# A mixture-of-experts stage in an order made on the chip, with quiet experts taken in fours

**Trace summary.** How to read it: one execution, slowest core, us unless ns; L and a number is a source line. 1 busy time by engine, 2 the same in 40 slices (tenths; PEclk the granted TensorE clock), 3 DMA queues, 4 the chain that set the end, 5 groups by cost and what they waited for, 6 DMA issues and landing times.

```text
span 1707.5 us, 18177 instructions
## 1 busy us (share of the span) xinstructions
PE 1460.0 (86%) x6234; PEld 817.1 (48%) x6234; DVE 881.9 (52%) x2004; ACT 319.7 (19%) x639; POOL 501.0 (29%) x540
## 2 busy tenths in 40 slices
PE   7999989999999999989999998493949493949376
PEld 6876646344444444348865778441414141414122
DVE  3987125232232323246125369998493939481854
ACT  3123313101111101030134011421212121221010
POOL 3000000000000000000000025777767767767673
PEclk9999999999999999999999999797879797969799
DMA  9729593999999999975220229999999999999996
GB/s 314 262 99 376 190 368 147 428 427 428 428 429 429 428 428 428 427 280 197 99 99 1 87 83 401 408 409 409 410 409 409 409 407 409 409 393 409 410 396 265
DMA packets 135278, 565.40 MB, mean 331 GB/s; under 512 B 11497, under 2 KB 17430, under 8 KB 122732
## 3 DMA queue, kind: packets, MB, share of 16 engines
q1 hardware_dynamic: 60588, 295.66, 43.3%
q0 software_dynamic: 74416, 268.84, 39.8%
q10 hardware_dynamic: 208, 0.09, 0.0%
HBM read 563.49 MB, written 1.06 MB: 331 GB/s over the span
## 4 chain that ended last, share of the span: by engine, by line
PE 75%; DMA 11%; issue 7%; DVE 4%; POOL 3%; ACT 1%; SPq 0%; DVEq 0%; ACTq 0%; POOLq 0%
PE psum L409 55%; PE psum L1016 17%; DMA ring<-in_peer_v_dram,attnT 3%; DMA ring<-in_peer_u_dram,attnT 3%; POOL ring L1162 2%; DMA ring<-in_ada_w_dram 2%; DMA dft<-in_peer_v_dram,attnT 1%; DVE scratch L2117 1%; DMA tok<-in_peer_v_dram,attnT 1%; DMA ring<-in_w_in_dram 1%; PE psum L417 0%; PE psum L760 0%; PE psum L766 0%; DVE ring L1961 0%; DVE ring L1963 0%
## 5 line engine op out<-in xcount | busy, mean ns | idle before, releaser
L1016 PE MATMUL psum<-ring,arena 128*128 128x512 f32 x772 | 354.5, 616 | 168.6 <-DMA ring<-in_peer_v_dram,attnT 168.6
L409 PE MATMUL psum<-ring,arena 128*64 128x512 f32 (+1 forms) x1552 | 343.8, 595 | 1.4 <-DVE arena L1822 1.4
L2117 DVE CUSTOM_DVE_ANT_0 scratch<-ring,psum 128x1024 f32<-128x1024 f32 x216 | 260.1, 1220 | 157.8 <-DMA ring<-in_peer_u_dram,attnT 150.1
L1016 PEld LDWEIGHTS psum<-ring,arena 128*128 128x128 f32 x772 | 149.6, 197 | 370.9 <-issue 230.1
L1162 POOL DMA_INDIRECT dft<-in_peer_u_dram,attnT x10 | 9.5, 949 | 1001.6 <-DVE attnT L2087 997.4
L409 PE MATMUL psum<-actT,ring 128*128 128x256 f32 (+1 forms) x1424 | 259.1, 344 | 7.6 <-issue 3.9
L409 PEld LDWEIGHTS psum<-actT,ring 128*128 128x128 f32 x1424 | 232.0, 192 | 34.9 <-issue 11.7
L1162 POOL DMA_INDIRECT ring<-in_peer_v_dram,attnT x218 | 209.4, 960 | 71.9 <-issue 59.9
L1162 POOL DMA_INDIRECT ring<-in_peer_u_dram,attnT x216 | 204.0, 944 | 84.1 <-issue 47.8
L409 PEld LDWEIGHTS psum<-ring,arena 128*64 128x64 f32 (+1 forms) x1552 | 110.6, 137 | 219.1 <-issue 205.7
L1439 ACT ACTIVATE arena<-ident,attnT 128x128 f32<-128x128 f32 x226 | 85.6, 398 | 273.9 <-PE psum L1016 271.7
(11 more groups left out here) (390 smaller groups left out, 1419.1 us busy)
## 6 DMA issues: line engine op xcount, KB each, us to landing
ring<-in_w_gate_dram SPq DMA_DIRECT2D x32, 2048.0 KB, 12.1
ring<-in_w_up_dram SPq DMA_DIRECT2D x32, 2048.0 KB, 16.6
ring<-in_w_down_dram SPq DMA_DIRECT2D x32, 2048.0 KB, 14.3
ring<-in_w_in_dram SPq DMA_DIRECT2D x15, 2048.0 KB, 15.6
ring<-in_ada_w_dram SPq DMA_DIRECT2D x12, 2048.0 KB, 11.5
ring<-in_w_out_dram SPq DMA_DIRECT2D x4, 2048.0 KB, 8.1
ring<-in_peer_wq_dram SPq DMA_DIRECT2D x4, 2048.0 KB, 12.8
ring<-in_w_attn_out_dram SPq DMA_DIRECT2D x2, 2048.0 KB, 8.2
```

The costliest lines, as they stand in the source:

```text
L409: return nc.tensor.matmul(o, lhsT, rhs, start=(k == 0), stop=(k == n - 1))
L1016: last = nc.tensor.matmul(psum[:, 4 + 2 * t + n, :], diag[:, i, :], rowbufs[b][:, n * 512:(n + 1) * 512], start=first, stop=final)
L2117: V.tensor_tensor_reduce(dotjunk[:, i % junk, :], rowbufs[b], x, 1.0, 0.0, ALU.mult, ALU.add, dots[:, t, k:k + 1]).then_inc(ev("dotted"), 1)
```

**Timings so far.**

| What | Value |
|---|---|
| Time, median of 3 runs | 1711.62 us |
| Profiled execution, its time / its span | 1709.35 us / 1707.5 us |
| TensorE matmul busy, whole span | 1460.0 us (86%) |
| VectorE busy, whole span | 881.9 us (52%) |
| Chain that ended last | TensorE 75%, DMA 11% |
| First gate product of the expert stage starts at | 275.36 us |
| One pair of experts, start to start (chain pieces at 700.81 and 729.96 us) | 29.15 us |
| Last TensorE piece of the expert stage | 729.96 us, 12.00 us long |
| From 350 to 496 us: TensorE busy, granted clock, DMA share, GB/s | 145.95 of 146.00 us, 1.00, 1.01, 429 |
| From 1130 to 1160 us (table rows): DMA share, GB/s | 1.03, 409 |

**Task.**

```python
def hierarchical_moe(xn, w_group, b_group, w_expert, b_expert, w_gate, w_up, w_down):
    ...
    weights = p_group[:, None] * jax.nn.softmax(top_val, axis=-1)
    expert_id = (g_sel[:, None] * EXPERTS_PER_GROUP + top_idx.astype(jnp.int32)).reshape(-1)
    ...
    def run_block(args):
        tok, wt, e = args
        xb = xt[tok]
        hmid = jax.nn.silu(xb @ w_gate[e]) * (xb @ w_up[e])       # (., 1024) @ (1024, 512), twice
        return (hmid @ w_down[e]) * wt[:, None].astype(xb.dtype)  # (., 512) @ (512, 1024)
    ...
    out = jnp.zeros((t, d), xn.dtype).at[slot_token].add(ys.reshape(-1, d))

def peer(h, wq, keys1, keys2, u_tab, v_tab):
    ...
        eidx = jnp.take_along_axis(cidx, pos, axis=-1)
        g = jax.nn.softmax(best, axis=-1)
        a = jnp.einsum('chkd,cd->chk', u_tab[eidx], xc)
        wgt = (jax.nn.gelu(a.astype(jnp.float32)) * g).astype(xc.dtype)
        return jnp.einsum('chk,chkd->cd', wgt, v_tab[eidx])
```

**Change tried.** Four experts (0 to 3) keep their places as the first two pairs. The others are sorted on the chip by how many tokens they have: extra blocks of experts with over 64 tokens and then experts with over 32 tokens ("hot") come next, in pairs as before; all the rest follow in fours with 32 slots each (`both_narrow`). For a four, rows are gathered once, the gate, up and down products are made for two experts and then for the other two, and the result rows are mixed back once. The routing on VectorE works out each expert's place and two trip counts before the slots; the list of experts by place (`elist`) is made after the first gathered rows, and SyncE waits for it from the third pair on. In the last stage the picks of the third turn are computed after the second turn's dot products instead of before them.

```diff
 PIECE = 4096
-STEPS = EXPERTS // 2
-MAXSTEPS = (EXPERTS + EXTRA) // 2
+NARROW = 32
+FIXED = 4
+MAXHOT = 2 * T // (NARROW + 1)
+PAIRS, MAXPAIRS = EXPERTS // 2, (EXPERTS + EXTRA) // 2
+MINWIDE, MAXWIDE = FIXED // 2, (FIXED + EXTRA + MAXHOT + 1) // 2
 PH, PKEYS, PTOP = 8, 128, 16
...
@@ -731,6 +734,15 @@
                         last = mm(psum[h * CAP:(h + 1) * CAP, bank_, :], lhs[:, k, h * CAP:(h + 1) * CAP], w[:, k, cols], k, nk)
                 last.then_inc(ev(done), 1)
 
+            def both_narrow(bank_, lhs, slots, cols, nk, done, a):
+
+                for k in range(nk):
+                    for h in range(2):
+                        w = ring[:, slots + h, :].rearrange("p (k n) -> p k n", k=nk)
+                        r = slice(CAP * a + NARROW * h, CAP * a + NARROW * (h + 1))
+                        last = mm(psum[r, bank_, :], lhs[:, k, r], w[:, k, cols], k, nk)
+                last.then_inc(ev(done), 1)
+
             def landed_both(slots, i):
                 for h in range(2):
                     pe.wait_ge(piece_in[slots + h], 16 * i + 16 * (base_use[slots + h] + 1))
...
@@ -777,6 +790,57 @@
                         mm(psum[:, MIX_BANK[n, t], :], pairT[:, t * P:(t + 1) * P], yrow[:, n * 512:(n + 1) * 512], 0, 1) \
                             .then_inc(ev("mix_full"), 1)
 
+            def narrow_T(a):
+
+                r = slice(CAP * a, CAP * (a + 1))
+                for k in range(4):
+                    last = nc.tensor.transpose(psum[:, 2, k * BOTH + CAP * a:k * BOTH + CAP * (a + 1)], hcols[r, k, :], ident[r, r])
+                last.then_inc(ev("hidT_full"), 1)
+
+            with pe.Fori(n_wide, n_iter, 2) as i:
+
+                landed_both(0, i)
+                pe.wait_ge(ev("rowsT_ready"), i + 1)
+                pe.wait_ge(ev("mixed"), 4 * i + 1)
+                both_narrow(3, xT, 0, slice(0, FF), KD, "gate_full", 0)
+                landed_both(2, i)
+                pe.wait_ge(ev("mixed"), 4 * i + 2)
+                both_narrow(4, xT, 2, slice(0, FF), KD, "up_full", 0)
+                pe.wait_ge(ev("pairx_ready"), 2 * i + 4)
+                rows_T(0, 4)
+                pe.wait_ge(ev("hid_ready"), i + 1)
+                pe.wait_ge(ev("mixed"), 4 * i + 4)
+                pe.sem_inc(pe_step, 1)
+                narrow_T(0)
+                landed_both(4, i)
+                pe.wait_ge(ev("hidT_ready"), i + 1)
+                for n in range(2):
+                    both_narrow(5 + n, hidT, 4, slice(n * 512, (n + 1) * 512), 4, f"down_full{n}", 0)
+                landed_both(0, i + 1)
+                both_narrow(3, xT, 0, slice(0, FF), KD, "gate_full", 1)
+                landed_both(2, i + 1)
+                both_narrow(4, xT, 2, slice(0, FF), KD, "up_full", 1)
+                pe.wait_ge(ev("pairw_ready"), 2 * i + 4)
+                pe.wait_ge(ev("mixed"), 4 * i + 3)
+                pe.sem_inc(pe_step, 1)
+                for t in range(NT):
+                    last = nc.tensor.transpose(psum[:, 7, t * P:(t + 1) * P], pairw[:, t, :], ident[:, :])
+                last.then_inc(ev("pairT_full"), 2)
+                rows_T(4, KD).then_inc(ev("rowsT_full"), 2)
+                pe.wait_ge(ev("hid_ready"), i + 2)
+                pe.sem_inc(pe_step, 1)
+                narrow_T(1)
+                landed_both(4, i + 1)
+                pe.wait_ge(ev("hidT_ready"), i + 2)
+                for n in range(2):
+                    both_narrow(5 + n, hidT, 4, slice(n * 512, (n + 1) * 512), 4, f"down_full{n}", 1)
+                pe.wait_ge(ev("pairT_ready"), i + 2)
+                for n in range(2):
+                    pe.wait_ge(ev(f"y_ready{n}"), i + 2)
+                    for t in range(NT):
+                        mm(psum[:, MIX_BANK[n, t], :], pairT[:, t * P:(t + 1) * P], yrow[:, n * 512:(n + 1) * 512], 0, 1) \
+                            .then_inc(ev("mix_full"), 1 if n or t else 5)
+
...
@@ -1090,11 +1154,11 @@
                     sp.wait_ge(ev(("gate_full", "up_full", "down_full1")[s // 2]), i)
                     expert_piece(s, experts[s % 2])
 
-            with sp.Fori(1, STEPS - 1) as i:
+            for i in range(1, FIXED // 2):
                 expert_step(i, (2 * i, 2 * i + 1))
-            sp.wait_ge(ev("trips_ready"), 1)
-            n_iter = sp.value_load(trips[0:1, 0:1], min_val=STEPS, max_val=MAXSTEPS)
-            with sp.Fori(STEPS - 1, n_iter) as i:
+            sp.wait_ge(ev("trips_ready"), 2)
+            n_iter = sp.value_load(trips[0:1, 0:1], min_val=PAIRS, max_val=MAXPAIRS)
+            with sp.Fori(FIXED // 2, n_iter) as i:
                 expert_step(i, [sp.value_load(elist[0:1, bass.ds(i * 2 + h, 1)], min_val=0, max_val=EXPERTS - 1) for h in range(2)])
...
@@ -1344,6 +1409,28 @@
                 nc.scalar.activation(pairT, psum[:, 7, 0:T], ACT.Copy).then_inc(ev("pairT_ready"), 1)
                 act.wait_ge(ev("down_full0"), i + 1)
                 nc.scalar.activation(yrow[:, 0:512], psum[0:BOTH, 5, :], ACT.Copy).then_inc(ev("y_ready0"), 1)
+
+            def narrow_silu(a, i):
+
+                r = slice(CAP * a, CAP * (a + 1))
+                act.wait_ge(ev("gate_full"), i + 1 + a)
+                nc.scalar.activation(silu[r, :], psum[r, 3, :], ACT.Silu).then_inc(ev("silu_ready"), 1)
+
+            def narrow_hidden(a, i):
+
+                r = slice(CAP * a, CAP * (a + 1))
+                act.wait_ge(ev("hidT_full"), i + 1 + a)
+                nc.scalar.activation(hidT[:, :, r], psum[:, 2, 0:4 * BOTH].rearrange("p (k c) -> p k c", k=4)[:, :, r], ACT.Copy).then_inc(ev("hidT_ready"), 1)
+
+            with act.Fori(n_wide, n_iter, 2) as i:
+                narrow_silu(0, i)
+                narrow_hidden(0, i)
+                narrow_silu(1, i)
+                act.wait_ge(ev("pairT_full"), i + 2)
+                nc.scalar.activation(pairT, psum[:, 7, 0:T], ACT.Copy).then_inc(ev("pairT_ready"), 2)
+                narrow_hidden(1, i)
+                act.wait_ge(ev("down_full0"), i + 2)
+                nc.scalar.activation(yrow[:, 0:512], psum[0:BOTH, 5, :], ACT.Copy).then_inc(ev("y_ready0"), 2)
 
...
-            ext, ext0 = sums[:, 0, 32:64], rt[:, 896:928]
+            sums = rt[:, 640:896].rearrange("p (r a n) -> p r a n", r=2, a=2)
+            ext, ext0 = sums[:, 0, 0, 32:64], rt[:, 896:928]
+            hot, hot0 = sums[:, 0, 1, 32:64], rt[:, 480:512]
+            place, lead = rt[:, 512:544], rt[:, 544:576]
             v(V.tensor_scalar(ext, cnt, float(CAP), None, ALU.is_gt))
             for r in range(2, BLOCKS):
                 v(V.scalar_tensor_tensor(ext, cnt, float(CAP * r), ext, ALU.is_gt, ALU.add))
-            v(V.tensor_copy(ext0, ext))
+            v(V.tensor_scalar(hot[:, FIXED:], cnt[:, FIXED:], float(NARROW), None, ALU.is_gt))
+            v_pair(V.tensor_copy(ext0, ext))
+            v_pair(V.tensor_copy(hot0, hot))
+            v_done()
             side, d = 0, 1
             while d < EXPERTS:
-                v(V.tensor_tensor(sums[:, 1 - side, 32:64], sums[:, side, 32:64], sums[:, side, 32 - d:64 - d], ALU.add))
+                v(V.tensor_tensor(sums[:, 1 - side, :, 32:64], sums[:, side, :, 32:64], sums[:, side, :, 32 - d:64 - d], ALU.add))
                 side, d = 1 - side, 2 * d
-            upto = sums[:, side, 32:64]
+            upto, hot_upto = sums[:, side, 0, 32:64], sums[:, side, 1, 32:64]
             v(V.tensor_tensor(ext0, upto, ext0, ALU.subtract))
...
-            pc, pp, po, pg = stat("pc", 4), stat("pp", 4), stat("po", 4), stat("pg", 4)
+            n_extra, n_hot, after, np_, nw_, wn_ = (stat(nm, 1) for nm in ("n_extra", "n_hot", "after", "np", "nw", "wn"))
+            v(V.tensor_scalar(n_extra, upto[:, EXPERTS - 1:EXPERTS], 0.0, None, ALU.is_gt))
+            for r in range(2, EXTRA, 2):
+                v(V.scalar_tensor_tensor(n_extra, upto[:, EXPERTS - 1:EXPERTS], float(r), n_extra, ALU.is_gt, ALU.add))
+            v(V.tensor_scalar(n_hot, hot_upto[:, EXPERTS - 1:EXPERTS], 0.0, None, ALU.is_gt))
...
+            v(V.scalar_tensor_tensor(nw_, n_hot, 2.0, n_extra, ALU.mult, ALU.add))
+            v(V.tensor_scalar(nw_, nw_, float(MINWIDE), None, ALU.add))
+            v(V.tensor_scalar(wn_, nw_, 2.0, None, ALU.mult))
+            v(V.tensor_scalar(n_extra, n_extra, 2.0, None, ALU.mult))
+            v(V.tensor_tensor(after, n_extra, hot_upto[:, EXPERTS - 1:EXPERTS], ALU.add))
+            v(V.tensor_copy(trips[:, 0:1], np_[0:1, :]))
+            v(V.tensor_copy(trips[:, 1:2], nw_[0:1, :]), "trips_ready")
+            v(V.tensor_tensor(lead, hot_upto, hot0, ALU.subtract))
+            v(V.tensor_tensor(place, iota[:, 0:EXPERTS], lead, ALU.subtract))
+            v(V.tensor_scalar(place, place, after, None, ALU.add))
+            v(V.scalar_tensor_tensor(lead, lead, n_extra, place, ALU.add, ALU.subtract))
+            v(V.scalar_tensor_tensor(lead, lead, float(FIXED), hot0, ALU.add, ALU.mult))
+            v(V.tensor_tensor(place, place, lead, ALU.add))
```

(113 more changed lines are left out.)

**Forecast.** Weight transfers at 428 GB/s were taken to bound the expert stage, almost level with TensorE; 6 to 7 us of slack won and about 6 us of routing lost cancel, other terms near 0: 1711 us, range 1703 to 1719.

**Outcome.** New time over old: 1.0042, so close to no change.

The changed kernel took 1718.7 us (median of ten, 1717.04 to 1721.86) and the kernel before, on the same chip, 1711.29 us: a ratio of 1.0042, 95% interval 1.0032 to 1.0053. So it is slower by some 7 us. The profiled execution took 1717.48 us with a span of 1715.7 us (1709.35 and 1707.5 us before).

A forecast was written before the change was run, and what follows sets the result against it.

The forecast's parts named there:

- the stream hides the fours' saving: Expert stage: 50 us or more of TensorE work saved won't reach the end; weight reads still take 441 us.
- the queue run empty: Expert stage: pauses for pieces and hidden transposes empty the DMA queue at times; with 10 us routing, 1720 us; slower 0.29.
- The routing's price: Before the expert stage: some 30 more tiny VectorE operations start the first gate product and weight stream about 6 us later.
- The slack: End of the expert stage: the last down pieces land before their use, leaving some 6 to 7 us to win.
- The later picks: Last stage: moving the third turn's picks shifts 15 us of VectorE work while gathers keep 409 GB/s; about 0.

**Why the prediction was wrong.**

It forecast 1711 us, no change; the kernel takes 1718.7 us, 7.4 us more than the 1711.29 us of before. **The main cause: the longer routing lets the stream of expert weights start later, and in this stage that stream sets the end, so the TensorE time that the fours save cannot make it good: the start from which the stream runs without a break (the issue of the first down pieces into freed slots of the ring, "new" below) came 8.64 us later, and the stage behind it got only 2.81 us shorter.** With the routing taken off the path of the first rows, those rows copied out early and the list of experts left out, the kernel took 1710.25 us where the changed kernel on the same chip took 1719.44 us.

- **That the stream hides the fours' saving: right.** The rate was 428 GB/s in the last third of the stage before and after, and TensorE waited 30.1 us for pieces where it had not waited at all. With only half of each down piece read, the changed kernel fell to 1675.8 us, while the stage of the kernel before, with the same halves, stayed at 462.89 us. The Trainium skill, "Perfetto Trace Analysis", section "Roofline", bounds a single active core by its 16 DMA engines at about 435 GB/s; the 428 GB/s here agree with it. Nor did the queue run empty, which the prediction had named as a way to a slower end: the DMA share was 1.00 to 1.01 from 311 us to the last pieces.
- **The routing's price, set at about 6 us: too low.** VectorE's chain did grow by 6.1 us (6.63 to 12.73 us). What the sum left out is what the wait does to TensorE. Before, the first gathering of rows followed the context products without a pause and took 3.81 us; now TensorE pauses 3.49 us, comes back at a granted clock of 0.50 (1.2 GHz), and needs 6.48 us. In the four other profiles with the long routing ahead of the gathering and nothing put into the pause it took 6.30 to 6.76 us, and in those without a pause before it 3.73 to 3.81 us. The token counts that the routing starts from came 1 us sooner in this profile, so the first gate product was 7.78 us late; a further 0.86 us was lost until the first new down pieces were issued, 26.49 us after the first product instead of 25.63 us, since VectorE worked out the list of experts first (284.71 to 291.02 us) and TensorE then waited 0.82 us for the first pair's weighted 0/1 matrix; with the list left out it was 25.62 us again. That makes 8.64 us. It compares one execution of each kernel, and the one of before was among its fast ones, at 1709.35 us.
- **The slack, set at 6 to 7 us: too high, and the term on which the sum turned.** The prediction took the spare time of the last down pieces, from their landing to their use, for what the stage could gain. It gained 2.81 us: from the first new down pieces to the last mixing 437.26 us went by before and 434.45 us after. The 6 to 7 us had two faults. They came from a median of 15.1 us over both pieces of a pair, while a product waits for the later one: that took 17.6 us, landed near 727.2 us and left 4.0 us. And the up pieces had less to spare. The times to landing of the last two up pieces (issued at 697.5 and 698.0 us) and the last two down pieces (709.2 and 709.6 us) before, then of the last two up pieces (704.7 and 705.3 us) and down pieces (714.7 and 715.2 us) of the changed kernel:

```profile
DMA to landing us min/median/max: 15.0/17.2/19.5
DMA to landing us min/median/max: 13.1/15.4/17.6
DMA to landing us min/median/max: 17.2/19.3/21.5
DMA to landing us min/median/max: 16.9/19.2/21.4
```

Before, the later up piece landed near 717.4 us and was used from about 719.7 us, half way through the gate and up products: 2.3 us to spare. Counted from the issue of the first new down pieces it lands hardly later in the changed kernel (417.2 us, before 416.4 us); it is only issued sooner and waits longer in the queue. TensorE now waits for it until 726.92 us, and behind it come the up product, the gathering, the hidden transposes and the down product, 17.16 us to the last mixing, where 18.55 us went by before. The 2.3 us to spare and the 1.4 us of shorter work, less the 0.7 us of later landing and 0.1 us from landing to use, make the gain. The later down piece, landed near 736.6 us, comes 0.5 us ahead of its use and so would have allowed hardly more. TensorE's timeline of the changed kernel at that point:

```profile
726.92 7.06 PE L412 MATMUL psum<-ring,arena 128*32 128x512 f32 x32 [1.14 <-DMA ring<-in_w_up_dram]
...
737.09 7.06 PE L412 MATMUL psum<-ring,arena 128*32 128x512 f32 x32 [0.57 <-ACT arena L1423]
744.08 3.70 PE L412 MATMUL psum<-tok,arena 128*128 128x512 f32 x8
```

- **The sum.** 8.64 us late at the start less 2.81 us is 5.83 us at the last mixing, and 5.63 us at the first table row. The rest up to the 8.2 us between the two spans came later, and 1.63 us of it at one place: 64 products for the queries, which the gathers wait for, took 9.01 us (granted clock 0.66 from 1045 to 1050 us) where they had taken 7.38 us. Whether the change causes that is open: they took 9.01 us in all nine profiles with the longer routing, but 9.79 us in the kernel before with halved down pieces.
- **That the fours might cost by themselves: no.** With all steps in pairs, and the rest of the change kept, the last mixing came 3.69 us later than with fours, 2.81 us of it lost in the stage itself.
- **The later picks, set at 0: not contradicted.** With them in their old place the kernel took 1717.64 us against 1719.44 us, with intervals that overlap, and its trace shows no difference that arose behind them.

**What to carry to other kernels.**

When two limits lie within one per cent of each other, a saving on one of them buys only the other's slack; look for what starts the other one, because what is lost ahead of that start reaches the end. Price a longer wait of TensorE with what follows it too: the work behind the pause may run at half clock. And before the tail's slack is counted as gain, follow each kind of transfer in it, and the last piece that a product waits for, from its landing to its use: the one with the least to spare sets the gain.

**What had not been expected of the hardware.**

- The same products at the same place ran at either clock from one execution to the next. The 32 context products, with the same instructions of TensorE up to there, took 7.15 us in one profile of the kernel before, at full clock from 262 us on, and 9.86 us in another, at half clock until 269 us. The Trainium skill, "TensorE: Matmul & The Clock Gate", part 1, says that the point at which the clock rises varies from run to run; the trace agrees, but the 7 us between these two are far more than the 500 ns either way that it gives. In the kernel before the gathering follows these products directly, which may be why its times spread so: over all comparisons they lay between 1707 and 1722 us, and executions over 1716 us had a mean granted clock of 0.929 to 0.932, against 0.934 to 0.938 for those under 1712 us. The changed kernel, whose gathering waits for VectorE anyway, spread over 1717 to 1722 us only. That this is the reason was not tested.
- Two products of 32 columns side by side keep the pace of two of 64 columns in float32, 0.226 and 0.219 us for each instruction, waits left out; in the last step of the stage, at full clock, 32 of them took 7.06 and 7.09 us.
